# Streaming the weights of a two-layer encoder in 62 transfers of two chunks instead of 124 of one

## The chip, the cores and the metric

The kernel runs on the 8 cores of one Trainium2 chip. Every core runs the same program on its own 32 of the 256 frames, with a copy of all weights and tables in its memory. The time of a run is that of its slowest core, in microseconds of device time. Work is spread over TensorE (PE, with its weight loads as PEld), VectorE (DVE), ScalarE (ACT), GpSimd (POOL) and the queue of SyncE (SP), which only issues transfers. Each core has 16 DMA engines, which serve both SP's queue (q1 in the profile) and GpSimd's queue (q0).

## The reference, cut to what matters

Two layers, each a gated token mixer followed by a PEER channel mixer (8 heads, the 16 best of 128 x 128 experts for each token and head), all in float32, D = 1024:

```python
for l in range(DEPTH):                                  # 2 layers
    mod = silu(c) @ ada_w[l] + ada_b[l]                 # six vectors: sh1 sc1 g1 sh2 sc2 g2
    h = rmsnorm(x, norm1_g[l]) * (1 + sc1) + sh1
    z = h @ w_in[l] + b_in[l]                           # conv value, conv gate, pool input, two gates
    y = sig(gA) * conv_branch(za, zb) + sig(gB) * pool_branch(zp)
    x = x + g1 * (y @ w_out[l] + b_out[l])
    h = rmsnorm(x, norm2_g[l]) * (1 + sc2) + sh2
    q = h @ wq[l];  s = q . keys[l];  expert = best 16 sums of the two halves, per head
    x = x + g2 * sum_k softmax_k * gelu(u_tab[expert_k] . h) * v_tab[expert_k]
return rmsnorm(x, final_g)
```

## The kernel before, in words

**The weight stream.** All dense weights are cut on the host into 124 chunks of 128 partitions x 2048 float32 (1 MB, a row of 8 KB for a partition), 62 for each layer, in the order of use: the list STREAM, with PLACE giving a chunk's number. A chunk of kind "ada" is a quarter of one modulation vector's matrix and is used by DVE (lines 577 and 580); one of kind "w" is a quarter of a group of 1024 output columns and is used by PE (line 883); "pool" (line 932) and "keys" (line 956) are one chunk each. In layer 0 the order is SH1, SC1 (chunks 0 to 7), GLU0 (8 to 11), SH2, then GLU1, ZP, GATE_A, GATE_B (16 to 31), G1, CO, pool, SC2, OUT, Q0 (49 to 52), keys (53), Q1 (54 to 57) and G2 (58 to 61). In layer 1 five modulation vectors come first (62 to 81), then GLU0 (82 to 85), the other mixer groups (86 to 101), CO, pool, OUT (107 to 110), Q0 (111 to 114), keys (115), Q1 (116 to 119) and G2 (120 to 123).

**The ring.** The chunks go through `ring`, 14 slots of 1 MB. SP issues them in order (line 336 in the profile). Before chunk n it waits until chunk n - 14 is used up, which DVE tells by `dve_used` and PE by `w_mm`, `pool_mm` or `score_mm`. Before chunk 90 it waits also until PE has done all but two of layer 0's 62 expert tokens (`v_mm`), so that only 8 chunks of layer 1's mixer (82 to 89) are brought in beside the gathers. Each slot has a semaphore `ring_full[slot]`, on which `wait_chunk` lets PE or DVE wait.

**The queries.** PE's order at the end of a mixer is: Q0's four chunks; the first chunk of Q1; `turn(l, Q0)`, the transposition of Q0's result (line 898); the second chunk of Q1; `scores(0)` (line 956); the last two chunks of Q1; `turn(l, Q1)`; `scores(1)`. DVE then makes the choice of experts of the first half of the heads from `scores(0)` and that of the second half from `scores(1)`, one behind the other (lines 718 to 783). In layer 1 the first four tokens' gathers are issued in two halves of 64 partitions each (EARLY), the lower ones as soon as the first half of the heads is chosen.

**The experts.** For each token (62 in layer 0, 32 in layer 1) GpSimd issues an indirect gather (line 398) of 128 rows of 8 KB from a table of 16384 rows, into one of five buffers of 1 MB; it waits until PE has used the buffer's last content (line 1016). DVE forms the dot products (line 816), ACT the activations, and PE the weighted sum. In layer 0, 24 ada chunks for later use are consumed by DVE between the tokens, one at every second token.

Of the kernel before, what the change touches and what calls it, by code (L numbers as in the profile page):

```python
# [25 lines left out]
P = 128  # L26
# [6 lines left out]
WINDOWS = (2, 4, 8, 16)  # L33
# [14 lines left out]
CHUNK = 2048  # L48
RING = 14
# [3 lines left out]
PREFETCH = 8  # L53


GLU0, GLU1, ZP, GATE_A, GATE_B, CO, POOL, OUT, Q0, Q1 = range(10)
# [24 lines left out]
STREAM = [(l,) + c for l in range(DEPTH) for c in ORDER[l]]  # L81
PLACE = {c: n for n, c in enumerate(STREAM)}
# [12 lines left out]
def build(nc, x, vectors, mask_in, inv_in, weights, experts, out):  # L95
    ctx = ExitStack()
    with ctx:
        def sb(name, shape, dt=F32):
            return ctx.enter_context(nc.sbuf_tensor(name, shape, dt))

        def sem(name):
            return ctx.enter_context(nc.semaphore(name))

        ring = sb("ring", [P, RING, CHUNK])
# [75 lines left out]
        PICK_BANK, GATE_BANK = MEAN_BANK, 1  # L180

        inputs_in = sem("inputs_in")
        ring_full = [sem(f"ring_full{s}") for s in range(RING)]
        dve_used = sem("dve_used")
        gather_full = [sem(f"gather_full{b}") for b in range(GBUF)]
        w_mm = sem("w_mm")
# [58 lines left out]

        def wait_chunk(eng, chunk):

            eng.wait_ge(ring_full[PLACE[chunk] % RING], 16 * (PLACE[chunk] // RING + 1))

# [63 lines left out]
        @block.sync  # L315
        def _(sp):
            sp.dma_start(vecs[:, :], vectors[:, :]).then_inc(inputs_in, 16)
            sp.dma_start(x_t[:, :, :], x[:, :, :]).then_inc(inputs_in, 16)
            sp.dma_start(mask[:, :], mask_in[:, :]).then_inc(inputs_in, 16)
            sp.dma_start(inv[:, :, :], inv_in[:, :, :]).then_inc(inputs_in, 16)  # L320
            for n, chunk in enumerate(STREAM):
                if n >= RING:

                    old = STREAM[n - RING]
                    if old[1] == "ada":
                        sp.wait_ge(dve_used, DVE_ORDER[old] + 1)
                    elif old[1] == "pool":
                        sp.wait_ge(pool_mm, old[0] + 1)
                    elif old[1] == "keys":
                        sp.wait_ge(score_mm, 2 * (old[0] + 1))  # L330
                    else:
                        sp.wait_ge(w_mm, W_ORDER[old] + 1)
                if n == PLACE[(1, "w", GLU0, 0)] + PREFETCH:

                    sp.wait_ge(v_mm, TOKENS[0] - 2)
                sp.dma_start(ring[:, n % RING, :], weights[n]).then_inc(ring_full[n % RING], 16)
            sp.wait_ge(fin_ready, 1)
            sp.dma_start(out[:, :, :], fin).then_inc(out_done, 16)
            sp.wait_ge(out_done, 16)
# [217 lines left out]
        def _(dve):  # L557
# [7 lines left out]
            def ada_step(chunk):  # L565

                l, _, v, i = chunk
                a = l * N_MOD + MOD_ORDER.index(v)
                acc = ada_acc[:, a % 2, :]
                wait_chunk(dve, chunk)  # L570
                for half in range(2):
                    k, w = 2 * i + half, ring[:, chunk_slot(chunk), half * D:(half + 1) * D]
                    if k == 0:
                        if a >= 2:

                            dve.wait_ge(ada_mm, a - 1)
                        last = dve.tensor_scalar(acc, w, c_act[:, 0:1], None, ALU.mult)
                    else:
                        dve.drain()  # L579
                        last = dve.scalar_tensor_tensor(acc, w, c_act[:, k:k + 1], acc, ALU.mult, ALU.add)  # L580
                last.then_inc(dve_used, 1)
# [264 lines left out]
        def _(pe):  # L846
# [20 lines left out]
            def project(l, g, src, at_, only=range(STEPS), before=None):  # L867

                n, count, tiles = number(l, g), tokens_of(l, g), tiles_of(l, g)
                width = min(D // tiles, HALF)  # L870
                for i in only:
                    if i == 0 and n >= 2:

                        pe.wait_ge(group_copied, n - 1)
                    wait_chunk(pe, (l, "w", g, i))
                    slot = chunk_slot((l, "w", g, i))
                    for k in (2 * i, 2 * i + 1):
                        if before:
                            before(k)
                        for q in range(D // width):  # L880
                            part, bank = (q, group_bank(g)) if tiles > 1 else (0, group_bank(g) + q)
                            w = k % 2 * D + q * width
                            last = pe.matmul(ps[part * count:(part + 1) * count, bank, 0:width],  # L883
                                             src[:, k, at_:at_ + count], ring[:, slot, w:w + width], start=(k == 0),
                                             stop=(k == KD - 1))
                    last.then_inc(w_mm, 1)
# [14 lines left out]
            for l in range(DEPTH):  # L901
# [19 lines left out]
                project(l, CO, conv, 0, before=lambda k: pe.wait_ge(swish_ready, l * KD + k + 1))  # L921

                wait_chunk(pe, (l, "pool", 0))
                pe.wait_ge(pooled_ready, l + 1)
                pe.wait_ge(group_copied, number(l, POOL) - 1)
# [98 lines left out]
def build_program(nc):  # L1024
    def given(name, shape):
        return nc.dram_tensor(name, shape, F32, kind="ExternalInput").ap()
    args = [given("in_x", [P, KD, WIN]), given("in_vectors", [P, NVEC]), given("in_mask", [P, WIN]),
            given("in_inv", [P, len(WINDOWS), 64]), given("in_weights", [len(STREAM), P, CHUNK]),
            [given(f"in_experts{l}", [EXPERTS, 2 * D]) for l in range(DEPTH)],
            nc.dram_tensor("out_x", [P, KD, OWN], F32, kind="ExternalOutput").ap()]  # L1030
    build(nc, *args)
# [65 lines left out]
```

## Time and profile before

| | us |
|---|---|
| median of 3 runs | 711.45 (711.36 to 713.34) |
| profiled execution, span of its slowest core (core 1) | 720.0 |
| spans of the 8 cores in it | 713.6 to 720.0 |
| DMA moved in the span | 230.08 MB, mean 320 GB/s |
| PE busy | 440.3 (61%) |
| DVE busy | 382.1 (53%) |
| ACT busy | 132.9 (18%) |
| POOL busy | 126.5 (18%) |

The profiled execution has a span of 720.0 us, 8.55 us (1.2%) above the median of the runs; the profile records no time around the span. Places in the trace are microseconds from the start of core 1's span. The layer 0 mixer runs to about 224 us, layer 0's experts to about 493, the layer 1 mixer to about 600, and layer 1's experts to about 713.

### The profile page before, as it was taken

The numbers are of one execution on the slowest core, as the hardware profiler recorded it, in microseconds if no ns is written. First come the engines' busy times: TensorE is split into PE (matmuls) and PEld (weight loads), VectorE is DVE, ScalarE is ACT, GpSimd is POOL, SyncE is SP. The second block draws the span as 40 slices with busy tenths as digits, with TensorE's granted clock in tenths as the row PEclk, the third lists the DMA queues.
The fourth block names the chain that finished last, engine by engine and source line by source line (L and its number), as shares of the span: only waits on it lengthen the run. The fifth ranks groups of instructions, "written<-read, shape, count | busy, mean of one in ns | idle before, by whom it ended". The sixth has DMA issues, their size and how long they took to land.

```text
span 720.0 us, 5898 instructions; the slowest of 8 cores (713.6 to 720.0 us)
## 1 busy us (share of the span) xinstructions
PE 440.3 (61%) x1880; PEld 176.3 (24%) x1880; DVE 382.1 (53%) x665; ACT 132.9 (18%) x436; POOL 126.5 (18%) x149
## 2 busy tenths in 40 slices
PE   0179994656721455856575666775985543566765
PEld 0133332323311111313121221232333222123221
DVE  3745997363394255554535555755381236474434
ACT  3001125002101111111111111223144101122222
POOL 1000033000002131212222222420012004233230
PEclk9998896668965595777578675977897685557555
DMA  8999999999999999999999999996999998999993
GB/s 255 329 337 335 327 329 326 333 339 332 336 327 335 327 336 333 332 330 337 333 337 336 326 339 335 314 337 212 330 337 346 338 331 239 277 326 337 333 334 147
DMA packets 32350, 230.08 MB, mean 320 GB/s; under 512 B 3776, under 2 KB 4032, under 8 KB 4544
## 3 DMA queue, kind: packets, MB, share of 16 engines
q1 hardware_dynamic: 18576, 131.14, 54.2%
q0 software_dynamic: 13744, 98.57, 42.2%
q8 instruction: 15, 0.25, 0.2%
q14 instruction: 15, 0.12, 0.1%
HBM read 229.56 MB, written 0.13 MB: 319 GB/s over the span
## 4 chain that ended last, share of the span: by engine, by line
DMA 53%; PE 23%; DVE 13%; issue 4%; ACT 3%; DVEq 2%; POOL 1%; SPq 0%; ACTq 0%; POOLq 0%
DMA gather<-in_experts,idx 36%; DMA ring<-in_weights 17%; PE ps L883 14%; PE ps L1016 4%; DVE product L816 3%; DVE ada_acc L580 3%; PE ps L863 2%; PE ps L898 1%; PE ps L998 1%; POOL gather L398 1%; DVEq L579 1%; ACT wz L549 1%; DVE gather L723 1%; ACT acts L544 1%; DVE gather L770 1%
## 5 line engine op out<-in xcount | busy, mean ns | idle before, releaser
L1016 PE MATMUL ps<-gather,wz 128*32 128x256 f32 (+1 forms) x504 | 129.5, 735 | 134.9 <-ACT wz L549 132.0
L816 DVE SCALAR_TENSOR_TENSOR product<-gather,ps 128x1024 f32<-128x1024 f32 x94 | 114.8, 1222 | 179.4 <-DMA gather<-in_experts,idx 157.5
L883 PE MATMUL ps<-ring,gather 128*32 128x256 f32 (+2 forms) x768 | 157.2, 581 | 35.5 <-DMA ring<-in_weights 23.2
L398 POOL DMA_INDIRECT gather<-in_experts,idx x93 | 95.7, 1030 | 412.0 <-PE ps L1016 245.8
L580 DVE SCALAR_TENSOR_TENSOR ada_acc<-ring,c_act,ada_acc 128x1024 f32<-128x1024 f32 x84 | 108.0, 1286 | 10.4 <-DMA ring<-in_weights 3.5
L998 PE MATMUL ps<-h_rows,sel 128*128 128x512 f32 x188 | 97.2, 613 | 1.5 <-ACT sel L532 0.8
L883 PEld LDWEIGHTS ps<-ring,gather 128*32 128x32 f32 (+2 forms) x768 | 54.3, 148 | 125.2 <-issue 98.8
L544 ACT ACTIVATE acts<-dots 128x1 f32<-128x1 f32 x94 | 19.2, 204 | 295.5 <-DVE product L816 292.0
L1016 PEld LDWEIGHTS ps<-gather,wz 128*32 128x32 f32 (+1 forms) x504 | 21.8, 154 | 187.5 <-ACT wz L549 181.9
L998 PEld LDWEIGHTS ps<-h_rows,sel 128*128 128x128 f32 x188 | 40.8, 269 | 100.1 <-issue 66.6
L863 PE MATMUL ps<-ones,ada_acc 128*128 128x1 f32 x192 | 34.4, 309 | 33.6 <-DVE ada_acc L580 33.6
L470 ACT ACTIVATE rows_sb<-ps 128x512 f32<-128x512 f32 (+2 forms) x22 | 12.7, 578 | 179.4 <-PE ps L883 175.4
L863 PEld LDWEIGHTS ps<-ones,ada_acc 128*128 128x128 f32 x192 | 35.6, 280 | 35.3 <-DVE ada_acc L580 34.1
L653 DVE TENSOR_TENSOR product<-gather,vecs 128x992 f32<-128x992 f32 x24 | 30.4, 1306 | 1.0
L532 ACT ACTIVATE sel<-ident 128x128 fp32r<-128x128 f32 x94 | 27.5, 294 | 12.6 <-DVE gate_w L808 12.6
L549 ACT ACTIVATE wz<-acts,gate_w 128x1 f32<-128x1 f32 x94 | 27.9, 297 | 6.5
L656 DVE TENSOR_REDUCE gather<-product 128x32 f32<-128x992 f32 x24 | 27.4, 1181 | 0.9
L366 POOL TENSOR_TENSOR gather<-gather,mask 128x376 f32<-128x376 f32 (+1 forms) x4 | 3.2, 800 | 122.2 <-ACT gather L477 122.2
L853 PE MATMUL ps<-red,mean_w 128*128 128x64 f32 (+2 forms) x18 | 5.5, 399 | 29.4 <-DVE red L607 29.4
L898 PE MATMUL ps<-ident,rows_sb 128*128 128x128 f32 (+1 forms) x84 | 14.7, 301 | 6.4 <-ACT rows_sb L470 4.8
L718 DVE MAX8 top_v<-ps 128x8 f32<-128x128 f32 x12 | 2.8, 286 | 28.6 <-PE ps L956 28.6
L975 PE MATMUL ps<-ident,pick_idx 128*64 128x64 f32 (+1 forms) x8 | 1.7, 316 | 24.5 <-DVE pick_idx L783 24.5
(110 smaller groups left out, 232.7 us busy)
## 6 DMA issues: line engine op xcount, KB each, us to landing
ring<-in_weights SPq DMA_DIRECT2D x124, 1024.0 KB, 33.2
gather<-in_experts,idx POOLq DMA_INDIRECT x93
vecs<-in_vectors SPq DMA_DIRECT2D x1, 400.0 KB, 3.8
x_t<-in_x SPq DMA_DIRECT2D x1, 376.0 KB, 4.4
inv<-in_inv SPq DMA_DIRECT2D x1, 128.0 KB, 6.3
out_x<-gather SPq DMA_DIRECT2D x1, 128.0 KB, 1.7
gather<-in_experts,idx_upper POOLq DMA_INDIRECT x4
mask<-in_mask SPq DMA_DIRECT2D x1, 47.0 KB, 5.0
```

Of the source, the lines that this page charges most:

```text
L398: pool.indirect_dma_start(gather[rows, n % GBUF, :], None, experts[l][:, :], bass.IndirectOffsetOnAxis(ap=places[:, m:m + 1], axis=0)).the ...
L532: act.activation(sel[:, n % 2, :], ident2[:, m:m + 1].broadcast_to([P, P]), ACT.Copy).then_inc(sel_ready, 1)
L544: act.activation(acts[:, m:m + 1], dots[:, m:m + 1], ACT.Gelu)
L549: act.activation(wz[:, n % NWZ, 63:64], acts[:, m:m + 1], ACT.Copy, scale=gate_w[:, m:m + 1]).then_inc(wz_ready, 1)
L580: last = dve.scalar_tensor_tensor(acc, w, c_act[:, k:k + 1], acc, ALU.mult, ALU.add)
L653: dve.tensor_tensor(taps[b], windows, w.unsqueeze(1).broadcast_to([P, CONV_T, TAPS]), ALU.mult)
L656: dve.tensor_reduce(conv[:, j, t:t + CONV_T], taps[b], axis=AX.X, op=ALU.add)
L816: dve.scalar_tensor_tensor(product[:, 0, :].rearrange("p (b n) -> p b n", b=2), gather[:, n % GBUF, 0:D].rearrange("p (b n) -> p b n", b=2 ...
L863: last = pe.matmul(ps[:, ADA_BANK, v * KD + j:v * KD + j + 1], ada_acc[:, a % 2, j * P:(j + 1) * P], ones[:, 0:1], start=True, stop=True)
L883: last = pe.matmul(ps[part * count:(part + 1) * count, bank, 0:width], src[:, k, at_:at_ + count], ring[:, slot, w:w + width], start=(k == 0),
L998: last = pe.matmul(ps[:, CAST_BANK + 2 * (n % 2) + half, :], sel[:, n % 2, :], h_rows[:, half * 512:(half + 1) * 512], start=True, stop=True)
L1016: last = pe.matmul(ps[q * s:(q + 1) * s, V_BANK, 0:width], wz[:, n % NWZ, 63 - col:63 - col + s], gather[:, n % GBUF, D + q * width:D + (q ...
```

## The change

Two neighbouring chunks, 2m and 2m + 1, are moved by one transfer of 2 MB into neighbouring slots. The host interleaves them, so that a partition's row of the pair is 16 KB without a gap. There are 62 transfers instead of 124, seven semaphores `ring_full` instead of fourteen, and both chunks of a pair wait on the same one. SP waits until both old chunks of the two slots are used up before it issues a pair. The wait on `v_mm` stays before chunk 90. The number of slots, the order of the chunks and the work of the other engines are unchanged.

```diff
@@ build
-        ring_full = [sem(f"ring_full{s}") for s in range(RING)]
+        ring_full = [sem(f"ring_full{s}") for s in range(RING // 2)]
...
         def wait_chunk(eng, chunk):
 
-            eng.wait_ge(ring_full[PLACE[chunk] % RING], 16 * (PLACE[chunk] // RING + 1))
+            eng.wait_ge(ring_full[PLACE[chunk] % RING // 2], 16 * (PLACE[chunk] // RING + 1))
...
-            for n, chunk in enumerate(STREAM):
-                if n >= RING:
-
-                    old = STREAM[n - RING]
+            for n in range(0, len(STREAM), 2):
+                for old in STREAM[n - RING:n - RING + 2] if n >= RING else ():
+
                     if old[1] == "ada":
                         sp.wait_ge(dve_used, DVE_ORDER[old] + 1)
...
-                if n == PLACE[(1, "w", GLU0, 0)] + PREFETCH:
+                if n == (PLACE[(1, "w", GLU0, 0)] + PREFETCH) // 2 * 2:
 
                     sp.wait_ge(v_mm, TOKENS[0] - 2)
-                sp.dma_start(ring[:, n % RING, :], weights[n]).then_inc(ring_full[n % RING], 16)
+                sp.dma_start(ring[:, n % RING:n % RING + 2, :].rearrange("p c n -> p (c n)"),
+                             weights[n // 2]).then_inc(ring_full[n % RING // 2], 16)
@@ build_program
-            given("in_inv", [P, len(WINDOWS), 64]), given("in_weights", [len(STREAM), P, CHUNK]),
+            given("in_inv", [P, len(WINDOWS), 64]), given("in_weights", [len(STREAM) // 2, P, 2 * CHUNK]),
@@ kernel
+    weights = np.ascontiguousarray(weights.reshape(-1, 2, P, CHUNK).transpose(0, 2, 1, 3).reshape(-1, P, 2 * CHUNK))
```

## Rows read from the trace of the kernel before

**Rows 1.** Cores: span from first to last instruction, mean granted clock.

```profile
core 1: 720.0 us, clock 0.728
```

**Rows 2.** The page: GB/s in 40 slices of the span, DMA queues, weight issues.

```profile
GB/s 255 329 337 335 327 329 326 333 339 332 336 327 335 327 336 333 332 330 337 333 337 336 326 339 335 314 337 212 330 337 346 338 331 239 277 326 337 333 334 147
...
q1 hardware_dynamic: 18576, 131.14, 54.2%
...
ring<-in_weights SPq DMA_DIRECT2D x124, 1024.0 KB, 33.2
```

**Rows 3.** Stages of core 1; the last two columns are DMA share and GB/s.

```profile
20.00:120.00 100.00, 78.18 (x244) 34.98 (x244) 71.87 (x76) 14.05 (x41) 14.36 (x16) 0.90 1.00 332
...
190.00:224.00 34.00, 9.87 (x63) 6.10 (x61) 30.32 (x125) 2.48 (x4) 0.00 (x0) 0.67 1.00 331
260.00:440.00 180.00, 112.59 (x304) 39.13 (x304) 92.14 (x118) 27.50 (x118) 41.53 (x40) 0.71 0.99 334
440.00:480.00 40.00, 26.59 (x88) 8.65 (x88) 28.33 (x37) 9.21 (x39) 13.48 (x12) 0.84 0.99 328
...
512.00:592.00 80.00, 54.20 (x508) 24.00 (x504) 34.45 (x79) 21.09 (x63) 8.76 (x16) 0.77 1.00 339
...
598.00:601.00 3.00, 0.96 (x5) 0.56 (x3) 2.63 (x13) 1.02 (x1) 0.94 (x1) 0.50 0.57 240
601.00:617.00 16.00, 3.11 (x10) 1.96 (x10) 7.40 (x27) 2.15 (x5) 7.27 (x8) 0.50 0.98 205
```

**Rows 4.** The same view of core 1, then core 0, between the layers.

```profile
488.00:492.00 4.00, 3.62 (x14) 0.99 (x12) 2.41 (x5) 1.20 (x5) 0.00 (x0) 0.93 0.04 14
...
492.00:496.00 4.00, 1.04 (x6) 0.42 (x4) 1.41 (x3) 2.71 (x4) 0.00 (x0) 0.98 1.02 426
```

**Rows 5.** Timeline of PE, layer 1's last queries: start, duration, instruction, idle before.

```profile
581.44 1.93 PE L883 MATMUL ps<-ring,gather 128*32 128x256 f32 x16 [6.08 <-DMA ring<-in_weights]
583.31 0.69 PE L898 MATMUL ps<-ident,rows_sb 128*128 128x128 f32 x2
584.00 1.93 PE L883 MATMUL ps<-ring,gather 128*32 128x256 f32 x16
585.71 1.09 PE L956 MATMUL ps<-ring,q_t 128*32 128x128 f32 x16
...
589.87 1.07 PE L883 MATMUL ps<-ring,gather 128*32 128x256 f32 x16 [1.77 <-DMA ring<-in_weights]
```

**Rows 6.** Timeline behind them: DVE's choice of experts, the first gather.

```profile
586.91 0.50 DVE L718 MAX8 top_v<-ps 128x8 f32<-128x128 f32 x2 [15.13 <-PE ps L956]
...
592.48 0.67 PE L956 MATMUL ps<-ring,q_t 128*32 128x128 f32 x16 [0.60 <-ACTq L519]
...
596.44 0.49 DVE L718 MAX8 top_v<-ps 128x8 f32<-128x128 f32 x2
...
599.94 0.94 POOL L398 DMA_INDIRECT gather<-in_experts,idx  x1 [54.38 <-DVE idx L746]
```

**Rows 7.** Timeline of the same place in layer 0.

```profile
184.80 1.94 PE L883 MATMUL ps<-ring,gather 128*64 128x512 f32 x8 [1.31 <-DMA ring<-in_weights]
186.67 0.66 PE L898 MATMUL ps<-ident,rows_sb 128*128 128x128 f32 x4
...
187.88 1.94 PE L883 MATMUL ps<-ring,gather 128*64 128x512 f32 x8 [0.56 <-DMA ring<-in_weights]
...
224.58 1.11 POOL L398 DMA_INDIRECT gather<-in_experts,idx  x1 [107.66 <-DVE idx L746]
```

**Rows 8.** Timeline of layer 1's mixer: OUT's last chunk, Q0.

```profile
561.48 1.93 PE L883 MATMUL ps<-ring,gather 128*32 128x256 f32 x16 [2.08 <-DMA ring<-in_weights]
...
569.56 5.79 PE L883 MATMUL ps<-ring,gather 128*32 128x256 f32 x64 [1.74 <-DVE gather L709]
```

**Rows 9.** Timeline after layer 0's experts: SP's issues, PE's first five mixer chunks.

```profile
490.65 20.57 SPq L336 DMA_DIRECT2D ring<-in_weights  x10
...
501.99 10.59 PE L883 MATMUL ps<-ring,gather 128*64 128x512 f32 x40 [2.25 <-DVE gather L631]
```

## The prediction, as put on record before the result

> **What bounds the kernel now.** I read the spans of the cores first [rows 1], since the sum has to be made against one core's execution: core 1's, with 720.0 us. The page's line of GB/s comes next [rows 2]. The reader should see that it stands at 326 to 346 in nearly every slice and has three holes: the start, slice 27 with 212 (between the layers), and slices 33 and 34 with 239 and 277. The table of stages says the same with the DMA engines' share [rows 3]: from 20 to 592 us the share is 0.99 to 1.00, whether weights are moved (332, 331 and 339 GB/s), gathers (328) or both (334). PE and DVE are busy half to three quarters of these stages. So the kernel is a stream of 230 MB with a few gaps, and a microsecond of compute matters only where it opens a gap.
>
> The largest gap for this change is the one after 598 us. There the weights of the mixer have landed, the first gather is issued at 599.94 [rows 6], and the engines' share is 0.57 [rows 3]. After that they move only 205 GB/s for 16 us, for the half-size gathers, and then the rest of the layer's gathers at full rate to the end. Nothing is left with which a late first gather could be made good.
>
> **What limits the rate.** A transfer lands 33.2 us after its issue in the median [rows 2], while at 332 GB/s a chunk of 1.05 MB takes 3.16 us. So some ten are in flight, and no transfer's own latency is exposed in the stream. The same engines with the same rows of 8 KB can do more: between the layers, where the cores pause one by one (core 1 at 14 GB/s from 488 to 492 us of its span), core 0 reached 426 GB/s for four microseconds [rows 4]. I conclude that what holds the eight streams at 332 is outside the engines, shared with other cores.
>
> **The change, part by part.**
>
> *Fewer, longer rows.* 62 transfers and 7936 rows fewer are worth nothing if a shared memory sets the rate. Gathers are rows from scattered places of a table, weights are 1 MB in one piece, and yet the rates are 328 against 331 to 339 [rows 3]; the shape of the source hardly shows. No row of before has a 16 KB row, so I bound it by the spread of those stages: the weights take 54.2% of the span [rows 2], 390 us, and 1.25% either way (half of what lies between 331 and 339) is 4.9 us less or more. I take 0, since the scattered rows have nearly the rate of the contiguous ones.
>
> The Trainium skill (DMA: Bandwidth & Descriptors, Measured) puts a transfer at about 2.0 us plus its bytes at 436 GB/s, and advises large ones. By that an estimate would be 62 x 2.0 = 124 us less if transfers ran one by one; the trace does not agree that this time is exposed, with 33.2 us to landing against 3.16 us between landings.
>
> *SP's waits.* A pair is issued when the second old chunk is used, so the first is issued one use later. This costs only if the ring runs dry. The thinnest place is at 490.65, where the wait on `v_mm` ends: six chunks (90 to 95) may then be issued at once, 19 us of stream, and the next needs chunk 82, used at 501.99 + 10.59/5 = 504.1 (40 matmuls are five chunks) [rows 9]; a pair needs 82 and 83, thus 506.2. The stream has work until about 510. Cost 0; if that cover were gone it would be 2.1 us. Queued behind SP's wait are only later weights. The wait on `v_mm` comes before the same chunk 90 as before.
>
> *The first chunk of each pair lands with the second.* The queue is served in order, so a pair lands when its second chunk landed before, and the first is late by about 3.1 us. Where this meets a waiting engine:
>
> - The start and the layer 0 mixer: DVE and PE get behind by up to 3 us, but the slots behind them stay full, and the stream is what sets the end there.
> - Layer 0's queries. PE took chunk 54 at 184.80, turned Q0, and took 55 at 187.88 [rows 7]. Now 54 waits to 187.88, and 54, the turn and 55 follow: 187.88 + 1.94 + 0.66 + 1.94 = 192.4 instead of 189.8. The first gather, 224.58, moves to 227.2. But the engines are at 1.00 up to 224 and beyond, with the weights of slots freed before: ten chunks of stream. A gather that comes 2.6 us later leaves 2.6 us more to weights which are needed anyway. Cost 0; without that cover 2.6 us.
> - OUT of layer 1: chunk 110, taken at 561.48, is a pair with 111 and comes near 564.7. PE's Q0 goes from 569.56 to 572.8, and ends near 578.6 instead of 575.35 [rows 8], or 580 where its last chunk (114, with 115) holds it. It is still done before the next pair comes at 584. Cost 0.
> - Layer 1's queries, the place that counts. PE waited for 116 until 581.44, turned Q0 until 584.00, and had 117 without a wait [rows 5]. Chunk 119 came at 589.87, three chunks in 8.43 us or 2.81 each, so 117 landed at 584.0 at the latest by the missing wait and about there by the spacing. As a pair both come at 584.0. Then 116 (1.93), turn (0.63), 117 and `scores(0)` follow as before: everything to DVE's start at 586.91 [rows 6] moves by 584.00 - 581.44 = 2.56 us. The bounds are 0 (117 landed with 116) and 2.56. I take 2.56, as the spacing says. DVE's chain from there to the first gather has no wait in it that could absorb this: `scores(1)` ends at 593.15 and is wanted at 596.44 [rows 6]. It becomes later itself, as 118 waits for 119 at 589.87 and costs up to 1.93 more; that is 595.1 against 599.0. So the gather at 599.94 is issued at 602.5, into idle engines.
> - Layer 1's last four chunks (G2) land before the gathers either way.
>
> *Sharing of the engines.* From 260 to 440 us weights and gathers run side by side. If an engine takes turns between the queues row by row, rows of 16 KB give weights up to twice their old share while both wait. Gathers would come later, then faster. With the share at 0.99 and the weights held back by the ring, the bytes before layer 0's end are the same; cost 0.
>
> **Sum.** 0 + 0 + 2.56 = 2.56 us on 720.0, or 0.36%. On the median, 711.45 + 2.56 x 711.45/720.0 = 714.0; I put down 713.9, for the chance that the landing takes a little of it back. A measurement here tells 0.3%, or 2.1 us, from no change.
>
> **The rivals.**
>
> *Faster, by a better rate in the weights.* If longer rows raise the weight rate by 1.5%, 5.9 us are gained and 2.5 lost: 708.1. It decides from 0.65%, where it pays for the late pair, and is a measurable gain from 1.2%. Against it stand rows 4 and the equal rates of rows 3; for it, that no row tells what an engine loses between rows. Chance 0.27, of which 0.19 faster and 0.08 within 0.3%.
>
> *No late pair.* Engines drift apart and 116 and 117 land nearly together, or the slowest core of a run is one where PE is behind. The loss is 0 to 1: 711.9. For it: 117 had no wait of its own [rows 5]. Chance 0.14, all within 0.3%.
>
> *Slower, by a worse rate.* Longer rows could meet in the memory in a worse pattern; a 1.5% loss on 390 us is 5.9, with the late pair 719.8, with half of it 716.9. Against it: scattered rows did not suffer. Chance 0.12, slower. The Trainium skill (the same page, Latency and other measured facts) says that row pitches at large powers of two slow copies, with 207 GB/s of 214 at 512 KiB; the pitch goes here from 8 to 16 KB, and by that figure as an estimate the weights would lose 3%, 11.7 us. No row of before shows such a loss.
>
> *The forecast,* 712.5 to 715.2 by itself: chance 0.47, of which 0.32 is beyond 2.1 us and 0.15 within.
>
> Together: faster 0.19, within 0.37, slower 0.44. The range goes from 709.0 (rate 1.25% better, the pair late: 711.45 - 4.9 + 2.5) to 717.5 (rate near 0.9% worse), and leaves out about 0.1 below and 0.05 above.
>
> **What would show it.** Right: weight-only stages still at 331 to 339 GB/s; PE's wait on the ring ends near 584 and both Q1 chunks follow without one; first gather of layer 1 near 602.5, and a gap before it 2.6 us longer; layer 0's first gather near 227 and SP's release still near 490.7. Wrong: weight-only stages at 336 or more in the layer 0 mixer (rival faster) or under 328 (rival slower), the release at 490.65 moved by more than 2 us, or a hole near 510 us.

## The result, and the profile after

The change made the kernel slower: 717.88 us in the median (716.67 to 720.76, 4 runs) against 711.40, a ratio of 1.0102 with a 95% interval of 1.0078 to 1.0125. A second series gave 1.0115 (1.0085 to 1.0144). The forecast was slower by 0.35%, with 717.5 us as the upper end of its range.

The profiled execution of the changed kernel does not show this at first: its span is 718.9 us where the one of before was 720.0. From the page after, its cores, GB/s in 40 slices, the weight queue and the weight transfers:

```profile
core 1: 718.9 us, clock 0.695
...
GB/s 258 325 335 334 333 346 342 343 346 337 343 342 314 311 346 336 336 341 332 338 328 327 308 328 344 274 337 263 348 333 344 341 339 178 275 324 336 335 342 161
...
q1 hardware_dynamic: 9648, 131.13, 53.0%
...
ring<-in_weights SPq DMA_DIRECT2D x62, 2048.0 KB, 27.2
```

The stages of core 1 after (DMA share and GB/s last), beside [rows 3]:

```profile
20.00:120.00 100.00, 77.47 (x214) 32.48 (x216) 70.53 (x75) 9.40 (x28) 12.81 (x15) 0.89 1.00 336
...
190.00:224.00 34.00, 14.99 (x80) 8.33 (x76) 26.18 (x115) 3.07 (x5) 0.00 (x0) 0.66 1.00 345
...
440.00:480.00 40.00, 30.08 (x82) 11.12 (x83) 27.06 (x35) 8.46 (x36) 11.83 (x11) 0.67 0.94 309
...
598.00:601.00 3.00, 0.43 (x3) 0.03 (x1) 2.70 (x13) 1.02 (x1) 1.32 (x2) 0.50 0.01 5
601.00:617.00 16.00, 3.12 (x10) 1.97 (x10) 6.49 (x24) 2.02 (x4) 6.89 (x8) 0.50 0.94 199
```

Layer 1's queries and its first gather on core 1 after, beside [rows 5, 6]:

```profile
580.98 1.93 PE L883 MATMUL ps<-ring,gather 128*32 128x256 f32 x16 [4.25 <-DMA ring<-in_weights]
582.85 0.69 PE L898 MATMUL ps<-ident,rows_sb 128*128 128x128 f32 x2
583.47 1.94 PE L883 MATMUL ps<-ring,gather 128*32 128x256 f32 x16
...
599.41 0.94 POOL L398 DMA_INDIRECT gather<-in_experts,idx  x1 [55.29 <-DVE idx L746]
```

The reader sees the weight stages run faster than in [rows 3], a new dip in the line of GB/s (314 and 311 in slices 12 and 13), and idle engines before layer 1's gathers (share 0.01 where [rows 3] had 0.57). But no stage is 6 us longer than before. The reason came with two more traces of the kernel before.

### The profile page after: what moved, and what is told of

It is laid out like the page before. It is cut to its first block, busy times and chain, and to the rows that moved or that the text cites. A ratio compares the mean times of both kernels' runs of the same rounds, so it can differ in the third digit from the quotient of the medians.

```text
span 718.9 us, 5890 instructions; the slowest of 8 cores (708.6 to 718.9 us)
## 1 busy us (share of the span) xinstructions
PE 461.1 (64%) x1880; PEld 185.7 (26%) x1880; DVE 380.7 (53%) x665; ACT 132.3 (18%) x436; POOL 126.9 (18%) x149
## 4 chain that ended last, share of the span: by engine, by line
DMA 44%; PE 31%; DVE 14%; issue 3%; ACT 3%; DVEq 3%; POOL 1%; SPq 0%; ACTq 0%; POOLq 0%
DMA gather<-in_experts,idx 32%; PE ps L883 18%; DMA ring<-in_weights 13%; PE ps L1016 6%; PE ps L863 3%; DVE product L816 3%; DVE ada_acc L580 3%; PE ps L998 2%; PE ps L898 2%; DVEq L815 1%; ACT wz L549 1%; POOL gather L398 1%; DVE gather L723 1%; DVE red L607 1%; ACT acts L544 1%
## 5 line engine op out<-in xcount | busy, mean ns | idle before, releaser
L1016 PE MATMUL ps<-gather,wz 128*32 128x256 f32 (+1 forms) x504 | 133.7, 750 | 121.4 <-ACT wz L549 120.4
L883 PE MATMUL ps<-ring,gather 128*32 128x256 f32 (+2 forms) x768 | 168.5, 623 | 23.0 <-DMA ring<-in_weights 9.1
L398 POOL DMA_INDIRECT gather<-in_experts,idx x93 | 97.6, 1049 | 401.2 <-PE ps L1016 240.1
L883 PEld LDWEIGHTS ps<-ring,gather 128*32 128x32 f32 (+2 forms) x768 | 58.0, 156 | 118.9 <-issue 101.0
L863 PE MATMUL ps<-ones,ada_acc 128*128 128x1 f32 x192 | 37.5, 326 | 38.2 <-DVE ada_acc L580 38.2
L863 PEld LDWEIGHTS ps<-ones,ada_acc 128*128 128x128 f32 x192 | 39.0, 304 | 40.0 <-DVE ada_acc L580 38.7
```

Of the source, the lines that this page charges most:

```text
L398: pool.indirect_dma_start(gather[rows, n % GBUF, :], None, experts[l][:, :], bass.IndirectOffsetOnAxis(ap=places[:, m:m + 1], axis=0)).the ...
L863: last = pe.matmul(ps[:, ADA_BANK, v * KD + j:v * KD + j + 1], ada_acc[:, a % 2, j * P:(j + 1) * P], ones[:, 0:1], start=True, stop=True)
L1016: last = pe.matmul(ps[q * s:(q + 1) * s, V_BANK, 0:width], wz[:, n % NWZ, 63 - col:63 - col + s], gather[:, n % GBUF, D + q * width:D + (q ...
```

## The experiments

**The kernel before, twice more.** No edit.

> The kernel before, once more, beside the others of this series. Both theories expect 711.4 us within 0.3%. Its profile is wanted as a second trace of before: the one shown has a span of 720.0, 8.6 us above the median of the runs, and the changed kernel's profile (718.9) is below it although its runs are above. If the spans of this profile come near 710, the trace of before that the prediction was read from was a long execution, and its stage boundaries (first gather 224.6, release 490.65, first gather of layer 1 599.94) come earlier here, most of all after layer 0's mixer.

> The kernel before, for a trace of this series: ratio 1.000 within 0.2%, spans of 703 to 710 us.

Ratios 1.0009 (0.9990 to 1.0029) and 0.9997 (0.9987 to 1.0008). The spans of the eight cores are 700.7 to 707.4 and 702.4 to 708.4 us, where the first trace of before had 713.6 to 720.0. That one was a long execution: from 20 to 120 us its weights came at 334 GB/s in the mean over the cores (332 on core 1), where both new traces have 340. From the second new trace, core 6 (its slowest):

```profile
20.00:120.00 100.00, 78.98 (x244) 35.42 (x244) 72.19 (x76) 14.03 (x41) 14.37 (x16) 0.89 1.00 341
```

So comparisons below are made with these two. The table has start times in us, each the mean over the eight cores of one trace: PE's first projection, the first of CO, Q0 and Q1 in layer 0, the first gather, SP's release (the issue of chunk 90, when the wait on `v_mm` ends), and the same places in layer 1. The two new traces of before agree within 0.6 us in each column. Each other row is one trace, and such a trace can be off by 2 us or more: kernels with the same layer 0 mixer as before have their first gather at 220.2 to 222.7.

| kernel | GLU0 | CO | Q0 | Q1 | gather | release | OUT, l. 1 | Q0 | Q1 | gather | span |
|---|---|---|---|---|---|---|---|---|---|---|---|
| before, as first shown | 44.6 | 138.0 | 174.4 | 184.4 | 224.4 | 488.0 | 554.0 | 566.0 | 577.4 | 596.5 | 717.1 |
| before, first new trace | 44.1 | 135.8 | 171.2 | 180.5 | 220.3 | 480.2 | 546.4 | 556.8 | 567.3 | 586.3 | 705.1 |
| before, second new trace | 43.9 | 136.3 | 171.0 | 180.8 | 220.9 | 479.9 | 546.8 | 557.3 | 567.5 | 586.3 | 705.3 |
| coupled singles | 46.5 | 139.0 | 175.0 | 183.9 | 223.5 | 480.5 | 546.5 | 561.2 | 571.9 | 590.1 | 708.9 |
| 2 MB, rows of 8 KB | 47.2 | 139.1 | 175.3 | 184.5 | 224.2 | 482.6 | 548.9 | 564.3 | 575.0 | 592.9 | 712.7 |
| changed kernel, second trace | 47.7 | 139.1 | 175.3 | 184.5 | 224.1 | 481.6 | 547.6 | 563.7 | 574.7 | 592.9 | 712.1 |
| pairs in layer 0's mixer | 47.9 | 142.7 | 176.9 | 186.1 | 226.1 | 483.2 | 549.3 | 559.6 | 570.2 | 589.0 | 708.2 |
| pairs beside the gathers | 44.3 | 137.8 | 172.7 | 182.5 | 222.7 | 482.7 | 548.8 | 560.3 | 570.8 | 589.5 | 708.9 |
| pairs behind the release | 44.0 | 136.0 | 172.5 | 182.4 | 222.7 | 480.5 | 545.9 | 559.6 | 570.0 | 588.6 | 708.3 |
| pairs in layer 1's last groups | 44.1 | 135.9 | 170.8 | 180.2 | 220.2 | 481.0 | 547.5 | 561.2 | 572.4 | 590.4 | 709.0 |

**What of the change costs: its waits, its transfers or its rows.** Three kernels and the changed one again. The first two keep each chunk in one piece in memory, as before; the edits show the issue alone.

```diff
 # 2 MB in one transfer, rows of 8 KB
-                sp.dma_start(ring[:, n % RING:n % RING + 2, :].rearrange("p c n -> p (c n)"),
-                             weights[n // 2]).then_inc(ring_full[n % RING // 2], 16)
+                sp.dma_start(ring[:, n % RING:n % RING + 2, :],
+                             weights[n // 2].rearrange("c p n -> p c n")).then_inc(ring_full[n % RING // 2], 16)
```

> Transfers of 2 MB with a pair's waits, but each row 8 KB long (two rows for a partition). Theory A, the pair (first chunk late, slots freed two at a time) costs the time: this is as slow as the changed kernel, 716 to 719 us. Theory B, the 16 KB row costs it (what a row does to the gathers that share the engines, or to the memory): this is within 0.3% of before, 710 to 713.5.

```diff
 # coupled singles: two transfers of 1 MB, the changed kernel's waits; a chunk waits for 32 a pair
-                sp.dma_start(ring[:, n % RING:n % RING + 2, :].rearrange("p c n -> p (c n)"),
-                             weights[n // 2]).then_inc(ring_full[n % RING // 2], 16)
+                for k in range(2):
+                    sp.dma_start(ring[:, (n + k) % RING, :],
+                                 weights[n + k]).then_inc(ring_full[n % RING // 2], 16)
```

> 124 transfers of 1 MB with 8 KB rows as before, but issued two at a time after both old chunks are used, and every chunk waits for both of its pair. Theory A (the pair's waits): 716 to 719 us, as the changed kernel. Theory B (the 16 KB row): 710 to 713.5. If this differs from the 2 MB transfer with 8 KB rows, the size of a transfer counts by itself.

```diff
 # the kernel before, weights laid out as in the changed one
-                sp.dma_start(ring[:, n % RING, :], weights[n]).then_inc(ring_full[n % RING], 16)
+                sp.dma_start(ring[:, n % RING, :], weights[n // 2][:, n % 2 * CHUNK:(n % 2 + 1) * CHUNK]
+                             ).then_inc(ring_full[n % RING], 16)
```

> The kernel before with its 124 transfers and waits, but the weights lie in memory as in the changed kernel, so that the 8 KB rows of a transfer stand 16 KB apart. Theory A: 710 to 713.5. Theory B, if it is the place of the rows in memory: 716 or more; if it is the length of a row in the engines: 710 to 713.5.

> The changed kernel once more. Both theories: ratio to before near 1.010. Its profile is wanted beside those of this series, since the first trace of before was a long execution. Theory A (the late first chunk of a pair, at the start and at layer 1's queries) says layer 0's first gather is 3 to 6 us later than in a typical trace of before (223.0 mean over the cores), the engines have a hole there, and layer 1's first gather is 7 to 9 us later (586.2). Theory B (the 16 KB row slows the gathers beside it) says the first gather of layer 0 is near 223 and layer 0's experts take 4 us or more longer.

(The 223.0 named there stands at 220.3 in the first new trace of before; measured by that, the first gather of the changed kernel is 3.8 us later.)

| kernel | median us (before) | ratio, interval |
|---|---|---|
| coupled singles | 713.92 (710.49) | 1.0035 (1.0014 to 1.0057) |
| 2 MB, rows of 8 KB | 716.44 (710.49) | 1.0077 (1.0055 to 1.0099) |
| changed kernel, rows of 16 KB | 718.95 (711.25) | 1.0115 (1.0085 to 1.0144) |
| singles, 8 KB rows 16 KB apart | 712.36 (710.49) | 1.0034 (1.0015 to 1.0053) |

The waits of a pair alone cost 0.35%. Moving the pair as one transfer costs 0.35% to 0.4% more: these two kernels ran in one series, 716.44 against 713.92 us, and all eight runs of the first are above the median of the ten of the second. For the longer row a third step of some 0.3% is possible, but it is between two series and the intervals overlap. (The singles with rows set apart have neither; they lose 0.34% too, a loss of the layout that the long rows, which leave no gap, need not have.) The coupled singles came out between what the two theories allowed, slower than theory B and faster than theory A: the pair's waits are a part of the cost and not the whole.

What the transfer adds is seen at the start, where DVE is idle and takes each chunk as it lands. DVE on core 0, chunks 0 to 3; first before (second new trace):

```profile
11.45 0.74 DVE L577 TENSOR_SCALAR ada_acc<-ring,c_act 128x1024 f32<-128x1024 f32 x1
...
20.82 2.64 DVE L580 SCALAR_TENSOR_TENSOR ada_acc<-ring,c_act,ada_acc 128x1024 f32<-128x1024 f32 x2 [0.88 <-DMA ring<-in_weights]
```

Coupled singles:

```profile
14.71 0.75 DVE L578 TENSOR_SCALAR ada_acc<-ring,c_act 128x1024 f32<-128x1024 f32 x1 [3.36 <-DMA ring<-in_weights]
...
20.87 5.38 DVE L581 SCALAR_TENSOR_TENSOR ada_acc<-ring,c_act,ada_acc 128x1024 f32<-128x1024 f32 x4 [1.30 <-DMA ring<-in_weights]
```

The changed kernel, second trace:

```profile
15.75 0.75 DVE L577 TENSOR_SCALAR ada_acc<-ring,c_act 128x1024 f32<-128x1024 f32 x1 [3.88 <-DMA ring<-in_weights]
...
23.02 4.02 DVE L580 SCALAR_TENSOR_TENSOR ada_acc<-ring,c_act,ada_acc 128x1024 f32<-128x1024 f32 x3 [2.42 <-DMA ring<-in_weights]
```

The second pair is taken at 20.87 with coupled singles, when chunk 3 was taken before (20.82), but at 23.02 in the changed kernel. In the mean over the cores it is 20.5, 21.3 with one transfer and rows of 8 KB, and 21.7 (22.3 in the first trace) with rows of 16 KB, against 20.7 before.

The same can be followed further on, since the trace has the packets of the weight queue and the 16 completion counts of each transfer. The table gives, in us and as means over the cores (for the counts, those whose counts are all recorded), when 20 MB of weights had been moved, when the tenth pair (chunks 18 and 19) was complete, and how far the first and the last count of one transfer lie apart over the first 30 transfers.

| kernel | 20 MB moved | tenth pair complete | counts of one transfer apart |
|---|---|---|---|
| before, the two new traces | 66.2, 66.6 | 70.2, 70.7 | 2.0, 1.9 |
| coupled singles | 66.7 | 70.1 | 1.8 |
| 2 MB, rows of 8 KB | 67.7 | 71.9 | 2.7 |
| changed kernel, second trace | 67.4 | 72.3 | 5.1 |

Coupled singles complete when two chunks did before. As one transfer the pair is later, and for two reasons. The bytes themselves are behind by about 1 us, most of it lost in the first 36 us. With rows of 16 KB the completion is behind by another 0.9 us: the parts of one transfer end further apart (5.1 us against 1.9). With rows of 8 KB the bytes fall back further, to 2.3 us at 56 MB, at 334 GB/s from 120 to 180 us where before has 341. In the changed kernel they do not. Its two stages before layer 0's experts, second trace, core 0:

```profile
20.00:120.00 100.00, 77.48 (x238) 34.27 (x238) 72.33 (x76) 11.48 (x37) 13.33 (x15) 0.92 1.00 339
120.00:180.00 60.00, 34.65 (x146) 16.32 (x148) 32.42 (x49) 12.98 (x25) 1.04 (x1) 0.68 1.00 340
```

So in the changed kernel nearly the same stream completes in coarser steps, and a pair is complete later than its second half was. Why the bytes lose their first microsecond, and why the parts end further apart, the runs do not show.

**Singles put back, place by place.** In the next kernels some pairs are issued as two transfers with a semaphore each; the rest stays as changed.

```diff
+        SPLIT = set(range(0, 7))          # pairs 0 to 6; queries: 53 to 59; both: the union
...
+                if n // 2 in SPLIT:
+                    sp.dma_start(ring[:, n % RING, :], weights[n // 2][:, n % 2 * CHUNK:(n % 2 + 1) * CHUNK]
+                                 ).then_inc(ring_full[n % RING], 16)
```

> The changed kernel, but chunks 0 to 13 come in 14 transfers of 1 MB with semaphores of their own (rows of 8 KB, 16 KB apart in memory). Theory A: the 2.4 to 4 us by which PE's first projection is late go, and with them the later first gather and the hole before layer 0's experts; 713.5 to 715.5 us if before is 710.5. Theory B: no change, 716.5 to 718.

> The changed kernel, but chunks 106 to 119 (the end of layer 1's mixer with OUT, Q0, keys and Q1) come in 14 transfers of 1 MB with semaphores of their own. Theory A: PE no longer waits for the second chunk of a pair in the queries, the first gather of layer 1 comes 2.5 to 4.5 us earlier: 713 to 715 us if before is 710.5. Theory B: no change, 716.5 to 718.

> Both: chunks 0 to 13 and 106 to 119 singly, the other 96 in 48 transfers of 2 MB with rows of 16 KB. Theory A: the two gains add, 710 to 712 us, within 0.3% of before. Theory B: most of the loss stays, 715 or more, since the transfers beside the gathers are the same as in the changed kernel.

Against 1.0115 for the changed kernel in this series: singles at the start 1.0089 (1.0071 to 1.0107), at layer 1's last groups 1.0067 (1.0045 to 1.0089), at both 1.0052 (1.0032 to 1.0072). By the difference the last groups are worth about 0.5%, though the intervals still touch. At the start the gain is inside the intervals, and the trace says why little was to be had: PE's first projection is back at 44.4 (mean of the cores), but GLU1 starts at 65.9 against 66.3 in the changed kernel and 61.5 before, since its first chunk, 16, is again the first of a pair. The expectation that 2.4 to 4 us would go there was wrong, and so was the one that both together reach 710 to 712 us: the median was 714.83, so half of the loss lies elsewhere.

**Pairs in one place only.** Here the singles lie in one piece in memory, as before.

```diff
+SPLIT = set(range(45, 62))                        # chunks 90 to 123 single, 0 to 89 in pairs
+SPLIT = set(range(0, 29)) | set(range(45, 62))    # pairs beside the gathers only (58 to 89)
+SPLIT = set(range(0, 45)) | set(range(53, 62))    # pairs behind the release only (90 to 105)
+SPLIT = set(range(0, 53)) | set(range(60, 62))    # pairs in layer 1's last groups only (106 to 119)
+SPLIT = set(range(29, 62))                        # pairs in layer 0's mixer only (0 to 57)
```

> The changed kernel, but chunks 90 to 123 (all that is moved after layer 0's experts) come in 34 transfers of 1 MB with semaphores of their own, each in one piece in memory; 45 transfers of 2 MB before that. Theory A (late first chunk at layer 1's queries, and a hole in the stream 12 to 24 us after its release at the chunk 90, since a pair waits for two uses): both go, ratio to before 1.001 to 1.004, DMA share after the release at 0.97 or more. Theory B (the rows of 16 KB beside the gathers): 1.007 or more.

> Pairs of 2 MB with rows of 16 KB only for chunks 58 to 89, those that are moved beside layer 0's gathers; the other 92 chunks singly. Theory A: within 0.3% of before, ratio 0.998 to 1.002. Theory B (long rows take turns from the gathers): 1.005 or more.

> Pairs of 2 MB only for chunks 90 to 105, those behind the release after layer 0's experts; the other 108 chunks singly. If the hole behind the release (DMA share 0.86 and 0.79 where before has 0.98 and 0.99) is worth what it looks, 2 us: ratio 1.002 to 1.004, with the hole in the trace. If the stream makes it good: 1.000.

> Pairs of 2 MB with 16 KB rows only for chunks 106 to 119 (pool, OUT, Q0, keys and Q1 of layer 1). If the late chunk there is most of the loss, as the differences of the earlier runs say (1.0115 less 1.0049, or less 1.0067 with those chunks single): ratio 1.005 to 1.007, with layer 1's Q1 and first gather 4 to 5 us late. If it is the 2.56 us of the prediction: 1.0035. If the late chunks only cost together with an earlier delay: 1.000 to 1.002.

> Pairs of 2 MB with 16 KB rows only for chunks 0 to 57 (layer 0's mixer). If its late first gather (3 to 4 us) is not covered by the weights still to come: ratio 1.002 to 1.004. If it is covered, as the prediction had it: 0.999 to 1.001.

The kernel with pairs beside the gathers was run once more with rows of 8 KB in the transfers of 2 MB:

> As the kernel with pairs only for chunks 58 to 89, but the transfer of 2 MB has rows of 8 KB. If the length of the row (its turn at an engine beside a gather's row) is the cost of that stretch: 0.999 to 1.001. If it is the pair: 1.002 to 1.004 again.

| pairs for chunks | ratio, interval |
|---|---|
| 0 to 57, layer 0's mixer | 1.0019 (1.0006 to 1.0032) |
| 58 to 89, beside the gathers | 1.0026 (1.0012 to 1.0040) |
| the same with rows of 8 KB | 1.0028 (1.0010 to 1.0045) |
| 90 to 105, behind the release | 1.0000 (0.9985 to 1.0015) |
| 106 to 119, layer 1's last groups | 1.0048 (1.0031 to 1.0065) |
| 0 to 89 | 1.0049 (1.0032 to 1.0066) |

The four places add up to 0.93%, and 0 to 57 with 58 to 89 to 0.45% where both together have 0.49%. So the loss is found within the intervals, and where it is. Three of these kernels came out between the ratios that their expectations gave: 0 to 89, beside the gathers with rows of 16 KB, and 106 to 119, where 1.005 to 1.007 had been expected if the place were most of the loss. It is about half.

*Layer 1's last groups, 0.48%, 3.4 us (2.2 to 4.6).* PE and POOL on core 0, before (second new trace):

```profile
569.98 1.94 PE L883 MATMUL ps<-ring,gather 128*32 128x256 f32 x16 [5.59 <-DMA ring<-in_weights]
571.85 0.69 PE L898 MATMUL ps<-ident,rows_sb 128*128 128x128 f32 x2
573.15 1.94 PE L883 MATMUL ps<-ring,gather 128*32 128x256 f32 x16 [0.61 <-DMA ring<-in_weights]
...
588.96 0.95 POOL L398 DMA_INDIRECT gather<-in_experts,idx  x1 [52.11 <-DVE idx L746]
```

The same in the changed kernel, second trace:

```profile
576.46 1.93 PE L883 MATMUL ps<-ring,gather 128*32 128x256 f32 x16 [5.50 <-DMA ring<-in_weights]
578.32 0.69 PE L898 MATMUL ps<-ident,rows_sb 128*128 128x128 f32 x2
578.94 1.56 PE L883 MATMUL ps<-ring,gather 128*32 128x256 f32 x16
...
594.09 0.95 POOL L398 DMA_INDIRECT gather<-in_experts,idx  x1 [53.87 <-DVE idx L746]
```

Unlike in [rows 5], chunk 117 does have a wait of its own before (0.61), 3.2 us behind 116. It had one in the first trace of before too, on all cores but core 1, which [rows 5] shows (0.51 to 1.20 us). Core 0 there:

```profile
580.44 1.94 PE L883 MATMUL ps<-ring,gather 128*32 128x256 f32 x16 [1.05 <-DMA ring<-in_weights]
```

With the pair, 116's matmuls and the turn (2.5 us, 576.46 to 578.94) come after the landing instead of before it. The second Q1 chunk is taken 5.8 us later and the first gather is issued 5.1 us later. With pairs only here the gather is 4.1 us later in the mean over the cores, of which 1.1 was there at the release already, before the first of these pairs. That leaves 3.0 us: 2.5 for the work that now stands behind the landing, and the rest for everything else.

*Layer 0's mixer, 0.19%, 1.4 us.* The first gather is 5.2 us later than in the trace of before from the same series. (The five traces with these pairs have it at 224.0 to 228.6, the seven with before's mixer, without the long one, at 220.2 to 222.7.) The weights still to come cover most of this. Not all seems covered: this is the engines' share on core 3, 222 to 234 us, in the changed kernel's first trace,

```profile
222.00:234.00 12.00, 3.21 (x8) 1.95 (x8) 5.55 (x13) 1.79 (x3) 4.53 (x5) 0.50 0.87 308
```

and before (second new trace):

```profile
222.00:234.00 12.00, 1.20 (x3) 0.38 (x2) 1.23 (x2) 0.71 (x2) 3.18 (x4) 0.50 0.98 336
```

In the mean over the cores the share is 0.82 in that trace, 0.97 in the changed kernel's second, 0.97 with pairs only here, and 1.00 in the two new traces of before. A share of 0.97 over 12 us is 0.4 us of stream, so this gap is a part of the 1.4 us and need not be all of it.

*Behind the release, 0.00%.* The ring does run thin, on some cores. Core 3 with pairs only there, and then the same core before (second new trace):

```profile
498.00:504.00 6.00, 6.00 (x30) 2.25 (x28) 0.00 (x0) 0.00 (x0) 0.00 (x0) 0.95 0.74 202
504.00:510.00 6.00, 6.00 (x28) 2.00 (x26) 1.76 (x5) 1.52 (x5) 0.68 (x1) 0.88 1.02 339
```

```profile
498.00:504.00 6.00, 6.00 (x29) 2.07 (x26) 0.00 (x0) 0.60 (x1) 0.00 (x0) 0.94 0.97 321
504.00:510.00 6.00, 6.00 (x26) 2.01 (x26) 3.65 (x7) 0.93 (x4) 0.68 (x1) 0.81 1.00 324
```

A share of 0.74 for 6 us is 1.4 us of stream on this core, but the kernel's time does not show it. A hole in a profile is a suspect, not a cost.

*Beside the gathers, 0.26%, 1.9 us.* It is not the length of a row: with 8 KB rows the ratio is 1.0028. The release is 2.2 us later than in the kernel with pairs only behind it (482.7 against 480.5), which was run in the same series and is as before up to chunk 90, and with rows of 8 KB 3.7 us later than before in its series (483.6 against 479.9). The engines' share from 440 to 470 us, when only gathers are left, is 0.93 in the changed kernel's second trace (core 0) where before has 0.98 (core 6):

```profile
440.00:470.00 30.00, 24.81 (x72) 9.32 (x70) 20.86 (x28) 6.37 (x27) 10.80 (x10) 0.71 0.93 303
```

With pairs only here the mean over the cores is 0.94. Why a pair costs anything there was not settled. With rows of 8 KB the share in those 30 us is 0.98 again and the loss is the same, so this row is not the explanation.

**An attempt to gain.** The engines idle between layer 0's last gather and the release of chunk 90 (share 0.04 on core 1 in [rows 4]). In the kernel before, one number was changed:

```diff
-                    sp.wait_ge(v_mm, TOKENS[0] - 2)
+                    sp.wait_ge(v_mm, TOKENS[0] - 5)
```

> The kernel before with one number changed: the release of chunk 90 waits for all but five of layer 0's tokens (when the last gather is issued) instead of all but two. The engines idle 4 to 6 us between the last gather and the first of these chunks; if that is the place where the stream is thin, weights fill it: ratio 0.993 to 0.998. If weights only slow the last gathers as much as they gain: 0.999 to 1.002.

It is slower, 1.0066 (1.0050 to 1.0083), which neither expectation had. The release comes 8.5 us earlier (471.4 in the mean), but layer 1's first projection comes 8.8 us later (501.6 against 492.8). Six chunks now move beside the last gathers, and the last of these lands at 488.9 instead of 480.9 (means of the five cores of each trace that record it). The stream then runs dry until PE frees slots: the engines' share from 498 to 504 us is 0.10 where before has 0.99. Of all kernels run here none beats the one before.

## Why the prediction was wrong

The direction was right and the size was not: 0.35% forecast, 1.02% measured, outside the range.

- *Rate of the weights: 0.* It held. From 20 to 120 us the mean over the cores is 340 GB/s in both new traces of before, and 338 and 340 in the two of the changed kernel, whose bytes are at most 1.3 us behind at any point of layer 0's mixer that was looked at. Both rivals on the rate (faster 0.27, slower 0.12) fell. The sign named for the faster one, 336 or more in the layer 0 mixer, did appear (336 and 345 on core 1), because the trace it was set against was slow, not because the rows were long. The 11.7 us for a wider row pitch that the prediction estimated from the Trainium skill (DMA: Bandwidth & Descriptors, Latency and other measured facts) were not borne out either: rows of 8 KB set 16 KB apart lose 0.34%, 2.4 us.
- *SP's waits: 0.* Right in the cost, 1.0000 with pairs only behind the release. The statement that the stream has work until 510 was wrong on some cores (share 0.74 from 498 to 504 on core 3).
- *"A pair lands when its second chunk landed before."* This step failed, and it is the largest miss. It holds for two transfers of 1 MB with a shared wait (second pair at 20.5 us against 20.7), which cost 0.35%. As one transfer the tenth pair was complete 1.5 us later with rows of 8 KB and 1.9 us later with rows of 16 KB; the kernels were at 1.0077, and at 1.0102 and 1.0115. So 0.35% to 0.8% of the time goes with moving the pair as one, of which the prediction had nothing. That its 0.36% is so near the 0.35% of coupled singles is in part luck: it took 2.56 us at one place and nothing elsewhere, while coupled singles wait for pairs in the whole stream, and no run has them at that place only.
- *Layer 1's queries: 2.56 us.* The place and the mechanism were right, the size somewhat small: 3.4 us with pairs only there. The work that now stands behind the landing is 2.5 us, as forecast. That 117 had no wait of its own on core 1 misled in the argument, not in the size, since with a wait the same 2.5 us move. The rest, up to 1 us, fits a pair that lands later than its second chunk did; it was not measured apart.
- *Layer 0's queries and mixer: 0, covered by "ten chunks of stream".* Wrong by 1.4 us (0.4 to 2.3). The first gather moved by 5.2 us with pairs only there, not by 2.6. With these pairs PE has no wait for weights left at Q1 (0.1 us at most in that trace, 1.31 in [rows 7]), so what it lost earlier in the mixer arrives in full. That the cover is thinner because the stream is done earlier is argued and not shown.
- *Sharing of the engines: 0.* The length of the rows indeed cost nothing there (1.0026 and 1.0028), but pairs as such cost 1.9 us, of which the prediction had nothing. The cause stays open.
- *The rival "no late pair"* fell: with pairs, layer 1's first gather is later in every trace that has them there than in the two new traces of before.

Behind the margins that were too wide stands one habit: all of them were read from one core of one execution, whose spans were 12 us above those of the two later traces of the same kernel. Its 720.0 us beside runs of 711.45 was noted and used only to scale the sum. How much of the miss came from this was not tested.

The Trainium skill (DMA: Bandwidth & Descriptors, Rules for kernel authors) advises transfers of at least 1 MiB for bandwidth, which both kernels follow; here 2 MiB brought no higher rate than 1 MiB (338 to 340 GB/s in the mean over the cores), and cost 1.02 to 1.15%. The 2.0 us for a transfer, from which the prediction makes its estimate of 124 us, is stated there (Anatomy of one DMA) for transfers that GpSimd issues; the weights here are issued by SP, and the estimate entered no sum.

## What to carry to other kernels

In this kernel, whose queue was already kept full, a larger transfer bought no rate and made completion coarser. Price such a change by when the first byte that a consumer needs is usable, at each place where an engine waits for the stream. Test the coupling apart from the transfer (two small transfers on one wait); the difference here was as large as the coupling itself. Read a wait on all cores before building on it: the one core shown here was the only one without it. And before reading margins, see how the profiled execution stands to the other runs: if it is longer by more than the effect in question, small slacks in it are not to be trusted.

## What the hardware showed that was not expected

- The last completion count of the tenth 2 MB transfer came 1.5 us after that of the second of two 1 MB transfers with the same bytes and rows, and 1.9 us after it with rows of 16 KB; about 1 us of this is bytes that moved later.
- The 16 completion counts of one transfer lay 1.9 us apart for 1 MB, 2.7 for 2 MB with rows of 8 KB, and 5.1 for 2 MB with rows of 16 KB, at rates of 338 to 340 GB/s.
- Rows of 8 KB that stand 16 KB apart in memory cost 0.34% (0.15 to 0.53) against rows without gaps, with the same transfers and waits.
- Two executions of one kernel differed by 12 us in the profile (717.1 and 705.2 in the mean over the cores), with the weight stream at 334 and 340 GB/s from 20 to 120 us.
